# Latent attention of two transformer layers: outputs with tokens on the partitions, negated maxima, three score banks, the first head ahead of the values

## The chip, the core and the metric

The kernel runs on one core of a Trainium2 chip. Its engines are TensorE (PE in the profile, with PEld for the loading of stationary weights), VectorE (DVE), ScalarE (ACT), GpSimd (POOL) and SyncE (SP, which issues the transfers). Each engine runs its own queue in order and the queues meet at semaphores. The metric is the device time of one execution in microseconds, as the median of several runs.

## The reference, cut to what matters

Two layers (DEPTH = 2) run over 256 context and 256 latent tokens of width 1024. Each has a feed-forward part, three mixers side by side (differential attention, multi-head latent attention, a Fourier mix), a gated merge and a second feed-forward part. The change touches the latent attention, and in passing the differential one:

```python
scale = (MLA_NOPE + MLA_ROPE) ** -0.5                       # 96 ** -0.5
q = split_heads(rms_norm(pcq, q_norm_g) @ w_uq, 8, 96)      # 8 heads
kv = split_heads(rms_norm(pckv, kv_norm_g) @ w_ukv, 8, 128) # 64 of key, 64 of value
s = qn @ kn.T + qr @ kr.T                                    # 64 + 32 roped columns
p = softmax(s * scale)
out = p @ v                                                  # heads merged: 512 columns
```

Latent queries read all 512 keys, context queries the 256 context keys. In the second layer the context side isn't needed any more, so there are only latent queries. All is float32; the kernel splits both operands of a large product in a high and a low part and takes three products (hi x hi, hi x lo, lo x hi).

## The kernel before

The work of the five engines is written out by hand, each engine's order in its own function, with the same stage names on all: `norm_and_pair`, `ffn`, `diff_attention`, `between`, `mla_attention`, `fourier`, merge, output projection. Nothing is reordered by a scheduler. Features lie on the partitions and tokens in the free dimension. There are eight PSUM banks of 512 columns.

**Weights.** A weight tile is a "unit". SP loads it raw, ACT rounds it to the high part (L929), DVE subtracts to get the low part (L1351), PE uses both (L472 to L474). The high and low buffers hold two units, so unit u is rounded once unit u-2 is used up. `A_KVV` and `A_UK` are the places of the value units and of the eight per-head units in that order: before, both value units come first, then heads 0 to 7.

**Between.** After the differential attention PE still has Fourier projections (`F0`, `F1`), rows that spread the reciprocal norms (L525), and the value pieces `kvv0`, `kvv1` (L657 to L660). DVE scales the differential output by these rows (L1589), and ACT takes the values out of PSUM (L1064).

**A head's features** (`mla_head` on PE): 9 matmuls for the query (128x512 in layer 0, 128x256 in layer 1), 6 of 512 columns for the keys, into two banks. Then a chain over three engines: DVE turns the roped rows (`mla_rope`, L1580 to L1582), ACT copies out the high parts (`mla_qk`, L1168 and L1170) and rounds the next unit, DVE takes the low parts (L1652, L1654) and the next unit's low halves. Banks alternate (0 and 1, or 4 and 5), and so do the buffers `MQ` and `MK`.

**Items.** An item is one block of 128 queries of one head: 32 items in layer 0 (per head two with 512 keys, two with 256), 16 in layer 1 (per head two with 512 keys). The loop of `mla_attention` is software-pipelined over t:

- PE: scores of item t+1 (L795 to L797, into bank 2 or 3), transposes of the probabilities of item t-2 (L680, one bank), and after each pair of items their outputs (L688: values stationary, 64 columns; the transposed probabilities of both items stream, 256 columns); at set items the features of the head after next.
- DVE: maximum of item t (L1527), times -scale (L1528), reciprocal of the sum and scaling of the probabilities of item t-1 (L1545, L1547), copy of a pair's output (L1551), rope and low parts.
- ACT: exponential with the sum (L1035) of item t, which waits for the transposes of item t-2 since there are two probability buffers; `mla_qk` where due; copy of the transposes of item t-2 (L1043).

`mla_fill` says at which t a head's features come. After the loop ACT and DVE split the outputs `YM` (L1238, L1743), and the Fourier stage starts with L828 on PE once the last output is copied.

## Time and profile before

| | us |
|---|---|
| median of 3 runs | 2421.96 (2417.33 to 2422.12) |
| the profiled execution's own time | 2419.54 |
| its span in the profile | 2417.7 |
| latent attention of layer 0 in the span | 653.25 to 778.70 |
| latent attention of layer 1 in the span | 1981.30 to 2057.76 |

The profile is one execution; its times are positions in the span. "Idle before" is how long the engine stood before that instruction, with what released it. TensorE's granted clock has two levels, 1.2 and 2.4 GHz, and is given as a share of the higher one, so 0.84 over a stretch is a mixture. A float32 matmul stands in the records twice (two passes) and in the program once; the split products (high and low parts) and the transposes stand once. The layer's two stages above are some 8% of the span.

### The profile page before, as it was taken

The page shows a single profiled execution, that of the slowest core. Times are in us where ns is not written, and L with a number is a line of the kernel's source. Part 1 is how long each engine was busy: PE and PEld are TensorE (multiplying, and loading weights), DVE is VectorE, ACT ScalarE, POOL GpSimd, SP SyncE. Part 2 cuts the span into 40 slices and gives each one's busy share as a digit, 9 for nine tenths or more (in the row PEclk, how much of TensorE's full clock was granted, in tenths as well). Part 3 has the DMA queues.
Part 4 walks back from the last instruction along what each step waited for, and adds up shares of the span by engine and source line. Part 5 has one row for each costly group of instructions (what it writes and reads, how often), then busy time and mean ns, then how long its engine had stood idle before and what let it go on. Part 6 is the DMA issues. An engine that isn't in the chain of part 4 may idle for free.

```text
span 2417.7 us, 29423 instructions
## 1 busy us (share of the span) xinstructions
PE 2286.6 (95%) x12136; PEld 1887.5 (78%) x12136; DVE 1047.8 (43%) x1786; ACT 854.4 (35%) x1421; POOL 78.3 (3%) x82
## 2 busy tenths in 40 slices
PE   5999999998877999999999999999999987998998
PEld 3778877786755888777787787778887875998998
DVE  3333333565455233452233235233336656456554
ACT  3322222444334222342222234222234444445443
POOL 1000000000000000000000010000000000001001
PEclk8999999999888999999999999999999999998999
DMA  7443343511110222244434334433224211454453
GB/s 293 154 154 144 141 150 136 181 59 38 55 34 33 90 102 92 75 178 162 150 129 157 137 113 175 162 136 113 98 77 174 88 59 66 153 170 148 171 196 122
DMA packets 63620, 306.10 MB, mean 127 GB/s; under 512 B 6400, under 2 KB 12288, under 8 KB 39424
## 3 DMA queue, kind: packets, MB, share of 16 engines
q1 hardware_dynamic: 54272, 237.12, 27.9%
q10 hardware_dynamic: 9216, 67.11, 7.2%
q8 instruction: 96, 1.57, 0.3%
q14 instruction: 36, 0.29, 0.0%
HBM read 298.97 MB, written 5.24 MB: 126 GB/s over the span
## 4 chain that ended last, share of the span: by engine, by line
PE 68%; DVE 4%; ACT 1%; issue 1%; DMA 1%; POOL 0%; DVEq 0%; ACTq 0%
PE ps L472 19%; PE ps L473 19%; PE ps L474 19%; PE ps L688 2%; PE ps L494 2%; DVE w_lo L1351 1%; PE ps L680 1%; PE ps L795 1%; PE ps L507 1%; PE ps L525 1%; PE ps L657 0%; PE ps L837 0%; PE ps L659 0%; PE ps L660 0%; PE ps L839 0%
## 5 line engine op out<-in xcount | busy, mean ns | idle before, releaser
L1351 DVE TENSOR_TENSOR w_lo<-w_raw,w_hi 128x1024 fp32r<-128x1024 f32 (+5 forms) x516 | 513.5, 1003 | 822.4 <-ACT w_hi L929 821.3
L929 ACT CAST w_hi<-w_raw 128x1024 fp32r<-128x1024 f32 (+5 forms) x516 | 445.7, 871 | 1145.5 <-PE ps L474 1111.8
L472 PE MATMUL ps<-xn_hi,w_hi 128*128 128x512 f32 (+1 forms) x2208 | 802.1, 363 | 21.7 <-DVE xn_lo L1407 10.9
L473 PE MATMUL ps<-xn_hi,w_lo 128*128 128x512 f32 (+1 forms) x2208 | 790.6, 358 | 0.0
L474 PE MATMUL ps<-xn_lo,w_hi 128*128 128x512 f32 (+1 forms) x2208 | 790.3, 358 | 0.0
L472 PEld LDWEIGHTS ps<-xn_hi,w_hi 128*128 128x128 f32 x2208 | 421.4, 191 | 108.6 <-issue 44.8
L474 PEld LDWEIGHTS ps<-xn_lo,w_hi 128*128 128x128 f32 x2208 | 420.8, 191 | 61.3
L473 PEld LDWEIGHTS ps<-xn_hi,w_lo 128*128 128x128 f32 x2208 | 421.2, 191 | 57.9
L472 PE MATMUL ps<-split_scratch,w_hi 128*128 128x512 f32 (+1 forms) x976 | 351.9, 361 | 0.3 <-issue 0.2
L473 PE MATMUL ps<-split_scratch,w_lo 128*128 128x512 f32 (+1 forms) x976 | 349.7, 358 | 0.0
L474 PE MATMUL ps<-split_scratch,w_hi 128*128 128x512 f32 (+1 forms) x976 | 349.4, 358 | 0.0
L472 PEld LDWEIGHTS ps<-split_scratch,w_hi 128*128 128x128 f32 x976 | 185.8, 190 | 30.4 <-issue 4.0
L474 PEld LDWEIGHTS ps<-split_scratch,w_hi 128*128 128x128 f32 x976 | 185.2, 190 | 27.0
L473 PEld LDWEIGHTS ps<-split_scratch,w_lo 128*128 128x128 f32 x976 | 185.5, 190 | 25.9
L1478 DVE TENSOR_TENSOR scratch<-scratch,ps 128x512 f32<-128x512 f32 (+1 forms) x88 | 54.7, 621 | 229.8 <-PE ps L474 229.8
L1292 POOL TENSOR_TENSOR scratch<-scratch 128x512 f32<-128x512 f32 (+1 forms) x49 | 59.1, 1206 | 1720.3 <-ACT scratch L1027 1707.1
L1457 DVE SCALAR_TENSOR_TENSOR x_res<-ps,gate_half,x_res 128x256 f32<-128x256 f32 x136 | 60.6, 480 | 107.0 <-PE ps L474 106.9
L688 PE MATMUL ps<-scratch 128*64 128x256 f32 (+1 forms) x240 | 68.3, 430 | 2.4 <-issue 1.2
L494 PE MATMUL ps<-ada_w,c_columns 128*32 128x512 f32 x528 | 68.2, 627 | 0.3 <-DVE mods L1368 0.3
L1035 ACT ACTIVATE x_res<-ps,score_negmax 128x512 f32<-128x512 f32 (+1 forms) x48 | 29.6, 616 | 108.5 <-PE ps L680 62.4
L972 ACT ACTIVATE xn_hi<-scratch,mods,norm_scale 128x256 fp32r<-128x256 f32 x88 | 48.6, 595 | 41.0 <-DVE scratch L1395 40.9
L795 PE MATMUL ps<-split_scratch 96*128 96x512 f32 (+1 forms) x48 | 23.7, 495 | 41.1 <-ACT x_res L1035 30.9
(146 smaller groups left out, 1583.4 us busy)
## 6 DMA issues: line engine op xcount, KB each, us to landing
w_raw<-in_up SPq DMA_DIRECT2D x88, 1024.0 KB, 4.8
ada_w<-in_ada ACTq DMA_DIRECT2D x64, 1024.0 KB, 7.8
w_raw<-in_merge SPq DMA_DIRECT2D x48, 768.0 KB, 4.3
w_raw<-in_dn SPq DMA_DIRECT2D x32, 768.0 KB, 4.8
w_raw<-in_dn SPq DMA_DIRECT2D x32, 640.0 KB, 4.2
w_raw<-in_proj SPq DMA_DIRECT2D x20, 1024.0 KB, 4.8
w_raw<-in_wout SPq DMA_DIRECT2D x16, 512.0 KB, 3.7
scratch<-in_ada SPq DMA_DIRECT2D x6, 1024.0 KB, 7.3
```

The costliest lines, as they stand in the source:

```text
L472: nc.tensor.matmul(out, w_hi, hi, start=first, stop=False)
L473: nc.tensor.matmul(out, w_lo, hi, start=False, stop=False)
L474: return nc.tensor.matmul(out, w_hi, lo, start=False, stop=last)
L494: ins = nc.tensor.matmul(ps[32 * j:32 * j + 32, B_ADA, :], cz[:, 4 * h + j, :], home[:, 512 * j:512 * j + 512], start=(h == 0), stop=(h == 1),
L688: ins = nc.tensor.matmul(ps[rows, B_O, 0:256], Vt[:, kc, vcols], WT[:, g % 2, kc, :], start=(kc == 0), stop=(kc == nk // P - 1))
L795: nc.tensor.matmul(out, q_hi, k_hi, start=True, stop=False)
L929: nc.scalar.copy(wh[:, u % 2, h, 0:w], raw[:, u % RAW, h, 0:w]).then_inc(hi_ready, 1)
L972: ins = nc.scalar.activation(xnh[:, c, st], nx[:, c % 2, st], ACT.Identity, bias=mods[:, s_, t0 + c:t0 + c + 1], scale=amul[:, s_, c:c + 1])
L1292: nc.gpsimd.tensor_tensor(acc[:, cols], acc[:, cols], sq[:, j % 2, cols], ALU.add).then_inc(acc_ready, 1)
L1351: nc.vector.tensor_tensor(wl[:, u % 2, h, 0:w], raw[:, u % RAW, h, 0:w], wh[:, u % 2, h, 0:w].bitcast(F32), ALU.subtract).then_inc(split_r ...
L1457: ins = nc.vector.scalar_tensor_tensor(out=xt, in0=ps[:, 2 * (q % 2), st], scalar=g, in1=xt, op0=ALU.mult, op1=ALU.add)
L1478: nc.vector.tensor_tensor(ht[:, b, cols], sil[:, b, cols], ps[:, 2 * (q % 2) + 1, cols], ALU.mult).then_inc(psum_free, 1)
```

## The change

1. **Outputs with tokens on the partitions.** For each item, not for each pair, PE multiplies with the transposed probabilities stationary (128 columns) and the head's 64 value columns streaming. Result: 128 tokens x 64 in one of two banks. DVE multiplies it by the reciprocal sum while it copies it out to `YT`. The scaling of the probabilities (L1547) goes, and the transposes wait for the exponential alone. After the loop 16 (layer 0) or 8 (layer 1) new transposes turn `YT` back into four banks, from which ACT and DVE split the output.
2. **Negated maxima.** One reduction with a negated result replaces L1527 and L1528; the scale moves into the copy of the queries out of PSUM. This is done in the differential attention too.
3. **Three score banks and three probability buffers.** PE issues the scores two items ahead instead of one. All heads from 1 on use banks 0 and 1 for their features (head 0 the banks 4 and 5).
4. **First head ahead of the values.** Unit, features, rope and copies of head 0 come before the values in `between`. The features of heads 2 to 7 come one iteration earlier on PE, right behind the same scores as before but one item's transposes earlier. On ACT and DVE the head's steps are shifted against the items, and ACT's copy of transposes now precedes `mla_qk`.

```diff
-A_Q23, A_K23, A_V, A_L, A_F, A_KVV, A_UK = 2, 3, 4, 6, 9, 11, 13
+A_Q23, A_K23, A_V, A_L, A_F, A_KVV = 2, 3, 4, 6, 9, 12
+A_UK = [11, *range(14, 21)]
...
-            h, off = divmod(t + 1, per)
+            h, off = divmod(t + 2, per)
...
-                pe.wait_ge(ylo_ready, FREE_NX + done["chunk"] + KVC)
-                piece(l, "kvv0.0")
-                piece(l, "kvv0.1")
+                done["chunk"] += KVC + QC
+                pe.wait_ge(ylo_ready, FREE_NX + done["chunk"])
+                mla_head(l, 0)
                 row(B_TR, 2 * nt, cols)
                 row(B_O, 3 * nt, cols)
-                piece(l, "kvv1.0")
-                piece(l, "kvv1.1")
...
+                for name in ("kvv0.0", "kvv0.1", "kvv1.0", "kvv1.1"):
+                    piece(l, name)
...
+                def token_outputs(t):
+
+                    h, _, _, _, nk = items[t]
+                    pe.wait_ge(wt_ready, a0 + t + 1)
+                    if t >= 2:
+                        pe.wait_ge(o_ready, done["pair"] + t - 1)
+                    for kc in range(nk // P):
+                        ins = nc.tensor.matmul(ps[:, B_OT[t % 2], 0:MLA_VD], WT4[:, t % 4, kc, :],
+                                               Vt[:, kc, h * MLA_VD:(h + 1) * MLA_VD],
+                                               start=(kc == 0), stop=(kc == nk // P - 1))
+                    ins.then_inc(pv_done, 1)
...
+                scores(1)
                 for t in range(len(items) + 3):
-                    if t + 1 < len(items):
-                        scores(t + 1)
+                    if t + 2 < len(items):
+                        scores(t + 2)
...
+                for c in range(4):
+                    pe.wait_ge(o_ready, done["pair"] - (3 - c) * 2 * len(item_list(l, 1)[0]))
+                    for tk in range(cols.start, cols.stop, P):
+                        ins = nc.tensor.transpose(ps[:, B_Y[c], tk:tk + P], YT[:, tk // P, c * P:(c + 1) * P], ident[:])
+                    ins.then_inc(turned_back, 1)
...
-                link(nc.vector.reduce_max(mx[:, a % 2, 0:n], src, AX_X))
-                nc.vector.tensor_scalar(nm[:, a % 2, 0:n], mx[:, a % 2, 0:n], -scale, None, ALU.mult
+                nc.vector.tensor_reduce(nm[:, a % 4, 0:n], src, axis=AX_X, op=ALU.max, negate=True
                                         ).then_inc(negmax_ready, 1)
...
-            def mla_weights(a, t, nk):
-                dve.wait_ge(exp_done, a + 1)
-                b = a % 2
-                link(nc.vector.reciprocal(rr[:, b, 0:1], sm[:, b, 0:1]))
-                p = Pm[:, t % 2, 0:nk]
-                nc.vector.tensor_scalar(p, p, rr[:, b, 0:1], None, ALU.mult).then_inc(w_ready, 1)
...
-                nc.scalar.copy(MQ[0:MLA_QD, h % 2, 0, cols], ps[0:MLA_QD, b, cols])
+                nc.scalar.activation(MQ[0:MLA_QD, h % 2, 0, cols], ps[0:MLA_QD, b, cols], ACT.Copy, scale=MLA_QD ** -0.5)
...
                 for t in range(len(items) + 2):
                     if t < len(items):
-                        scores_exp(a0 + t, (B_S + t % 2,), [Pm[:, t % 2]], MLA_QD ** -0.5, items[t][4])
-                    if mla_fill(l, t - 1) is not None:
-                        mla_qk(l, mla_fill(l, t - 1))
+                        scores_exp(a0 + t, (B_S + t % 3,), [Pm[:, t % 3]], items[t][4], a0 + t - 2 if t >= 3 else 0)
...
+                        nc.scalar.copy(WT4[:, (t - 2) % 4, 0:nk // P, :],
+                                       ps[:, B_TR, 0:nk].rearrange("p (k n) -> p k n", n=P)).then_inc(wt_ready, 1)
+                    head = mla_fill(l, t - (2 if l < DEPTH - 1 else 1))
+                    if head is not None:
+                        mla_qk(l, head)
...
+                    if t >= 4:
+                        h, _, _, col, _ = items[t - 4]
+                        dve.wait_ge(dve_chain, inverted[t - 4])
+                        dve.wait_ge(pv_done, done["pair"] + t - 3)
+                        nc.vector.tensor_scalar(YT[:, col // P, h * MLA_VD:(h + 1) * MLA_VD],
+                                                ps[:, B_OT[t % 2], 0:MLA_VD],
+                                                rr[:, (a0 + t - 4) % 8, 0:1], None, ALU.mult).then_inc(o_ready, 1)
+                    if mla_fill(l, t - 1) is not None:
+                        mla_rope(l, mla_fill(l, t - 1))
+                    if mla_fill(l, t - 2) is not None:
+                        mla_qk(l, mla_fill(l, t - 2))
```

How the rows stand now, at three places in the middle of layer 1's latent attention. First TensorE, around one head's two items. Before (L795 to L797 scores, L680 transposes, L688 a pair's outputs, L472 the start of the next features):

```order
L795 MATMUL ps<-split_scratch 128x512
L796 MATMUL ps<-split_scratch 128x512
L797 MATMUL ps<-split_scratch 128x512
L680 MATMUL ps<-ident,x_res 128x128 x4
L688 MATMUL ps<-scratch 64x256 x4
L795 MATMUL ps<-split_scratch 128x512
L796 MATMUL ps<-split_scratch 128x512
L797 MATMUL ps<-split_scratch 128x512
L680 MATMUL ps<-ident,x_res 128x128 x4
L472 MATMUL ps<-split_scratch,w_hi 128x256
```

The same place of the changed kernel (L798 to L800 scores, L683 transposes, L809 one item's outputs, L476 the start of the next features):

```order
L798 MATMUL ps<-split_scratch 128x512
L799 MATMUL ps<-split_scratch 128x512
L800 MATMUL ps<-split_scratch 128x512
L683 MATMUL ps<-ident,x_res 128x128 x4
L809 MATMUL ps<-scratch 128x64 x4
L798 MATMUL ps<-split_scratch 128x512
L799 MATMUL ps<-split_scratch 128x512
L800 MATMUL ps<-split_scratch 128x512
L683 MATMUL ps<-ident,x_res 128x128 x4
L809 MATMUL ps<-scratch 128x64 x4
L476 MATMUL ps<-split_scratch,w_hi 128x256
```

Each item now has its own four outputs of 64 columns, and one set stands between the transposes and the next features.

Second, VectorE at the same place, from a head's rope to the next maximum. Before:

```order
L1580 TENSOR_TENSOR rope_tmp<-ps,rope_m 32x256
L1581 TENSOR_TENSOR ps<-ps,rope_m 32x256
L1582 TENSOR_TENSOR ps<-ps,rope_tmp 32x256
L1545 RECIPROCAL prob_rsum<-prob_sum 128x1
L1547 TENSOR_SCALAR x_res<-x_res,prob_rsum 128x512
L1551 COPY x_res<-ps 64x256
L1652 TENSOR_TENSOR split_scratch<-ps,split_scratch 96x256
L1654 TENSOR_TENSOR split_scratch<-ps,split_scratch 64x512
L1351 TENSOR_TENSOR w_lo<-w_raw,w_hi 128x384
L1351 TENSOR_TENSOR w_lo<-w_raw,w_hi 128x256
L1527 TENSOR_REDUCE score_max<-ps 128x1
L1528 TENSOR_SCALAR score_negmax<-score_max 128x1
```

Of the changed kernel:

```order
L1599 TENSOR_TENSOR rope_tmp<-ps,rope_m 32x256
L1600 TENSOR_TENSOR ps<-ps,rope_m 32x256
L1601 TENSOR_TENSOR ps<-ps,rope_tmp 32x256
L1554 TENSOR_REDUCE score_negmax<-ps 128x1
L1692 RECIPROCAL prob_rsum<-prob_sum 128x1
L1699 TENSOR_SCALAR x_res<-ps,prob_rsum 128x64
L1673 SCALAR_TENSOR_TENSOR split_scratch<-ps,split_scratch 96x256
L1676 TENSOR_TENSOR split_scratch<-ps,split_scratch 64x512
L1378 TENSOR_TENSOR w_lo<-w_raw,w_hi 128x384
L1378 TENSOR_TENSOR w_lo<-w_raw,w_hi 128x256
L1554 TENSOR_REDUCE score_negmax<-ps 128x1
```

A maximum moved in between the rope and the low parts, the scaling of the probabilities (L1547) is gone, and the output's scaling (L1699) stands where the pair's copy was.

Third, ScalarE at the same place. Before (L1035 exponential, L1168 and L1170 the head's high parts, L929 rounding, L1043 copy of transposes):

```order
L1035 ACTIVATE x_res,prob_sum<-ps,score_negmax 128x512
L1168 CAST split_scratch<-ps 96x256
L1170 CAST split_scratch<-ps 64x512
L929 CAST w_hi<-w_raw 128x384
L929 CAST w_hi<-w_raw 128x256
L1043 COPY scratch<-ps 128x4x128
```

Of the changed kernel (L1056 exponential, L1208 copy of transposes, L1191 and L1193 the high parts, L950 rounding):

```order
L1056 ACTIVATE x_res,prob_sum<-ps,score_negmax 128x512
L1208 COPY scratch<-ps 128x512
L1191 ACTIVATE split_scratch<-ps 96x256
L1193 CAST split_scratch<-ps 64x512
L950 CAST w_hi<-w_raw 128x384
L950 CAST w_hi<-w_raw 128x256
```

The copy of the transposes moved ahead of the head's high parts.

## Rows read from the trace of the kernel before

**Rows 1.** The page's first line: the span.
```profile
span 2417.7 us, 29423 instructions
```

**Rows 2.** Busy time by engine, clock, DMA in both latent attention stages.
```profile
core 0: us, PE busy (x) PEld busy (x) DVE busy (x) ACT busy (x) POOL busy (x), PEclk, DMA share, GB/s
653.25:778.70 125.45, 94.19 (x379) 64.25 (x378) 69.44 (x194) 46.81 (x125) 0.00 (x0) 0.84 0.12 39
1981.30:2057.76 76.46, 55.98 (x266) 39.82 (x267) 49.40 (x123) 32.09 (x77) 0.00 (x0) 0.91 0.21 69
```

**Rows 3.** Timeline of PE, one head's period in layer 1.
```profile
start us, us, engine line op out<-in xcount [idle before <-releaser]
1998.21 0.36 PE L472 MATMUL ps<-split_scratch,w_hi 128*128 128x256 f32 x1
...
2000.75 0.40 PE L795 MATMUL ps<-split_scratch 96*128 96x512 f32 x1
...
2001.45 0.60 PE L680 MATMUL ps<-ident,x_res 128*128 128x128 f32 x4
2001.98 1.94 PE L688 MATMUL ps<-scratch 128*64 128x256 f32 x8
2005.36 0.50 PE L795 MATMUL ps<-split_scratch 96*128 96x512 f32 x1 [1.44 <-DVE split_scratch L1654]
...
2006.51 0.36 PE L472 MATMUL ps<-split_scratch,w_hi 128*128 128x256 f32 x1
```

**Rows 4.** Timeline of DVE in the same period.
```profile
2000.00 0.43 DVE L1580 TENSOR_TENSOR rope_tmp<-ps,rope_m 32x256 f32<-32x256 f32 x1
...
2001.60 0.49 DVE L1547 TENSOR_SCALAR x_res<-x_res,prob_rsum 128x512 f32<-128x512 f32 x1
2003.96 0.42 DVE L1551 COPY x_res<-ps 64x256 f32<-64x256 f32 x1 [1.87 <-PE ps L688]
...
2004.63 0.67 DVE L1654 TENSOR_TENSOR split_scratch<-ps,split_scratch 64x512 fp32r<-64x512 f32 x1
2005.23 0.88 DVE L1351 TENSOR_TENSOR w_lo<-w_raw,w_hi 128x384 fp32r<-128x384 f32 x2
2006.03 0.68 DVE L1527 TENSOR_REDUCE score_max<-ps 128x1 f32<-128x512 f32 x1
2006.74 0.15 DVE L1528 TENSOR_SCALAR score_negmax<-score_max 128x1 f32<-128x1 f32 x1
```

**Rows 5.** Timeline of ACT in the same period.
```profile
2002.15 0.69 ACT L1035 ACTIVATE x_res<-ps,score_negmax 128x512 f32<-128x512 f32 x1 [2.27 <-PE ps L680]
...
2003.08 0.58 ACT L1170 CAST split_scratch<-ps 64x512 fp32r<-64x512 f32 x1
...
2004.27 0.58 ACT L1043 COPY scratch<-ps 128x512 f32<-128x512 f32 x1
```

**Rows 6.** Timeline of PE in layer 0: starts of heads 2 and 7, one wait between.
```profile
665.12 0.78 PE L472 MATMUL ps<-split_scratch,w_hi 128*128 128x512 f32 x1
...
692.39 0.58 PE L795 MATMUL ps<-split_scratch 96*128 96x256 f32 x1 [2.75 <-ACT x_res L1035]
...
694.18 1.97 PE L688 MATMUL ps<-scratch 128*64 128x256 f32 x4
...
746.34 0.48 PE L472 MATMUL ps<-split_scratch,w_hi 128*128 128x512 f32 x1
```

**Rows 7.** Timeline of PE, the third item's scores, layer 0, then layer 1.
```profile
659.54 0.58 PE L795 MATMUL ps<-split_scratch 96*128 96x256 f32 x1 [4.74 <-ACT x_res L1035]
...
1987.88 0.77 PE L795 MATMUL ps<-split_scratch 96*128 96x512 f32 x1 [4.97 <-ACT x_res L1035]
```

**Rows 8.** Timeline of DVE in layer 0, scaling of the differential output.
```profile
643.48 1.62 DVE L1589 SCALAR_TENSOR_TENSOR scratch<-scratch,gain_sub,ps 128x512 f32<-128x512 f32 x2
```

**Rows 9.** Timeline of PE, layer 1: start of head 7, an output at the end.
```profile
2031.69 0.36 PE L472 MATMUL ps<-split_scratch,w_hi 128*128 128x256 f32 x1
...
2050.65 3.39 PE L688 MATMUL ps<-scratch 128*64 128x256 f32 x8
```

**Rows 10.** Timeline of PE: two-column float32 matmuls with 128 stationary columns.
```profile
602.84 1.84 PE L516 MATMUL ps<-mean_weights,x_res 128*128 128x2 f32 x16
```

**Rows 11.** Who waited for whom on PE, 512 to 602 us (differential attention, layer 0).
```profile
PE ps L710 <- ACT scratch L1035: 8.3, 6, 1.6
```

More of the change, by code:

```diff
@@ L458, in _ @@
         def _(pe):
-            done = dict(norm=0, group=0, chunk=0, item=0, pair=0, head=0, four=0)
+            done = dict(norm=0, group=0, chunk=0, item=0, pair=0, head=0, four=0, weights=0)
             def half(u, h, i=0, per=0):
@@ L1235, in _ @@
                 mla_attention(l)
[L1236 removed]
                 for c in range(4):
[L1238 removed]
+                    act.wait_ge(turned_back, 4 * l + c + 1)
+                    nc.scalar.copy(YMh[:, c, cols], ps[:, B_Y[c], cols]).then_inc(ymhi_ready, 1)
                 act.wait_ge(ydlo_ready, DIFF_HEADS * (l + 1))
```

169 lines of the change are left out of this document (85 added, 84 removed).

## The prediction

> **What bounds the kernel now.** I read the stages' windows first, then the timelines of PE, DVE and ACT side by side over one head's period, then the two ends of each stage. Almost everything outside the latent attention is untouched, so the question is what the two stages of 125.45 and 76.46 us hold [rows 2]. PE is busy for 94.19 and 55.98 us of them, so it waits 31.3 and 20.5 us. The clock shows 0.84 and 0.91: with two levels that is 32% and 18% of the time at 1.2 GHz, 40 and 14 us, in which some 20 and 7 us of full-speed work are lost. No other engine is near its limit (DVE 69 of 125 us). So each stage is bound by a chain that winds through PE, ACT and DVE once per head, with PE waiting at one point of it.
>
> In layer 1 the period is 2006.51 - 1998.21 = 8.30 us [rows 3]. PE's own part: features 2.54, scores 0.70, transposes 0.53, a pair's outputs 1.87, scores 0.80 after the wait, transposes 0.35; that is 6.8, and it waits 1.44 for the low half of the keys (L1654). Behind this stand, on DVE, the copy of the pair's output, which itself waited for PE's outputs, and the low parts; on ACT the exponential, which had waited for the transposes, since there are two probability buffers [rows 4, 5]. So the pair's 1.87 us of outputs and the exponential lie on the chain. In layer 0 the five periods from head 2 to head 7 take (746.34 - 665.12)/5 = 16.24 us; the long wait there (2.75) ends with an exponential [rows 6].
>
> **PE's work.** The 80 output matmuls of 256 columns become 160 of 64 columns, 160 records become 320. Eight old records took 1.87 us, 0.24 each [rows 3]. For a new record the nearest row has 128 stationary columns and streams two: 16 in 1.84 us, and with the last one's tail taken off 0.106 each [rows 10]; upwards 128 streamed columns (a transpose, 0.11 to 0.13) [rows 3] bound it. I take 0.107: 34 us for 38 before, 0.86 plus some 0.1 of turnaround per item of 512 keys. Added are the 24 transposes back: at 0.115 each they are 1.8 us in layer 0 and 0.9 in layer 1, all in the open at the stage's end. The sum on PE is near zero; what counts is the order.
>
> Here one rule of the Trainium skill speaks against this reading. TensorE: Matmul & The Clock Gate, section Back-to-back issue gap, lists 1 to 64 streamed columns at about 25 ns. By that the 320 records would be an estimated 8 us; the two-column row above has 0.106, so the stationary load sets it here, and I go by the row.
>
> **The period in layer 1, walked from the start of a head's features.** Query half 1.14 (2.54 less six wide records of 0.23), rope on DVE 1.4, done at 2.6, early enough. On PE: features 2.54, scores 3.24, transposes 3.77. ACT's copy of them now stands ahead of the head's high parts: 0.1 to wake, 0.48 to the next start, then the query copy 0.3 (as an activation with a scale; between 0.25 and 0.4) and the keys 0.58 [rows 5]: 5.2. The exponential (0.88 with its sum) is off this path. DVE's waiting instruction here is the query's low part; queued behind it are the splits and the next maximum. Low parts 0.33 and 0.67: 6.2. PE wakes at 6.25: scores 0.80, transposes 0.53, outputs 0.95, which now stand ahead of the features: 8.55. Before: 8.30. The scaling that goes (L1547, 0.49) [rows 4] and the second step of the maximum (0.15, some 0.08 of spacing) are already off this path, as is the new output copy (64 columns, between 0.16 and 0.42, I take 0.25). So the period is **not** shortened: four periods from head 3 to head 7 took (2031.69 - 1998.21)/4 = 8.37 and will take 8.55, -0.7 us in all.
>
> **The period in layer 0** in the same way, with 512 wide queries: query half 2.1, features 3.5, scores 4.2, transposes 4.7, outputs 5.65, scores of 256 keys 6.1, their transposes 6.4. ACT: copy to 6.85, high parts to 7.9. DVE: low parts 0.6 and 0.67, the splits 0.88, which stand ahead of the maximum, then 0.68 [rows 4]: 10.6. Exponential 11.45, PE's scores 12.25, transposes 12.8, outputs 13.2. PE's own work up to that wait ends at 8.55, so it waits 2.9. At full clock that is 13.2, where before it is 16.24 less 2.6 us of lost clock (32% of it at half speed), 13.6. The wait stays about as long as the 2.75 before, after which the clock was at 1.2 GHz (L688 at 0.43 per record) [rows 6], so I leave 2.0 us of loss in it: 15.2, a gain of 1.0 per period, **5 us** in all (from -1 to +14).
>
> **The starts.** Layer 1: PE stood 4.97 us before the third item's scores, and head 2's features came after [rows 7]. Now head 0 is worked out behind `F1.1`, and head 1's chain alone is in front. It costs a wait: DVE can take head 0's rope only after the scaling of the differential output (0.82 a head) [rows 8], ACT's `mla_qk` of head 0 stands ahead of the value copies, and the second value unit is rounded after it. Walked, PE waits 1.9 us before `kvv1` in layer 1 and 2.7 in layer 0. Then in layer 1: features of head 1 end at 1982.9, low parts at 1985.4, features of head 2 start at 1986.1, its chain meets no transposes yet, and head 3 starts at 1992.6 instead of 1998.21 [rows 3]: **+5.6 us**. In layer 0, PE is stopped in the third iteration by the first exponential, near 660.6, and head 2 starts at 662.7 at full clock, 664.5 with half-speed stretches, instead of 665.12 [rows 6], with one item's transposes (0.5) still to do: **+1 us** (-1 to +2).
>
> **The ends.** Layer 1 from head 7's features to the Fourier stage took 2057.76 - 2031.69 = 26.07 us [rows 2, 9], with three waits and outputs at half speed (3.39 instead of 1.94). Now: 6.25 to the last head's scores, then 1.3 of scores, twice 0.5 and 0.95 with them, four times 1.45 and one last output: 11.2; copy and transposes back 1.3: 18.7. With 1.5 for the clock 20.2: **+5.9 us** (+2 to +8). Layer 0: 778.70 - 746.34 = 32.36; now 11.4, 12.2, 0.9 of wider splits, 0.9 of small waits, 2.3 for the turning back, and 2.2 of clock: 29.9, **+2.5** (0 to +5). The Fourier stage finds ScalarE's high parts done while PE transposes: +0.5 in each layer (0 to +0.7). In the differential attention 0.1 off each of six waits [rows 11]: +0.5, with 0 below.
>
> **The sum.** Layer 0: 1 + 5 + 2.5 = 8.5. Layer 1: 5.6 - 0.7 + 5.9 = 10.8. Others 1.5. Together 20.8 us. The profiled execution took 2419.54 (span 2417.7) [rows 1]; its counterpart would be 2398.7. The median of runs lies 2.4 above it, so the median goes from 2421.96 to **2401**, -0.9%. A measurement of this kernel can tell about 0.2%, 5 us.
>
> **The rivals.**
> (a) *The clock falls more often.* An output now streams 64 columns in the time of 128 loaded ones, next to the wait of each period; the clock was low after waits of 2.75. For it: layer 1's waits grow from 1.44 to 1.7 and what stands ahead of them streams less. Against: in layer 1 the clock held through its waits of 1.44 (all periods of 8.3 to 8.4). If layer 1's periods and end ran half their 55 us at 1.2 GHz, that costs some 14 us net of waits, and layer 0 at 0.70 instead of 0.84 another 12: 5 us **slower**, 2427. It decides from 21 us of lost clock on. 13%, of which 9 slower and 4 within 0.2%.
> (b) *Only the ends gain.* The chain is as long in both layers, since DVE's splits and low parts stand ahead of the maximum; the new wait before `kvv1` takes the starts' gain. 2.5 + 5.9 less small losses: 4 to 12 us, 2414. 21%, 14 of it faster by over 0.2%.
> (c) *Layer 0 runs at full clock*: periods of 13.2 add 10, the end 2, the start 2: 2387. 12%.
> (d) *Outputs cost by streamed columns.* A quarter of the old 0.24 is 0.06 per record: 0.38 us less per 512-key item on the path. In layer 1 that is one item in each of five periods and seven at the end (4.6), in layer 0 half an item a period and some five at the end (3): 8 us more, 2393. The two-column row speaks against it. 2%. By the 25 ns of the Trainium skill (the page and section named above) it would be an estimated 14 us more.
> The forecast, a gain of 12 to 28, has 52%.
>
> **How the numbers follow.** Faster by over 0.2%: 52 + 14 + 12 + 2 = 80%; within 0.2%: 7 + 4 = 11%; slower 9%. The range of 2386 to 2421 leaves out most of (a), (d), and the weakest of (b).
>
> **What would show it.** Right: periods of about 8.5 us in layer 1 and 15 in layer 0; PE waiting before the first scores of a new head, for L1676 in layer 1 and for the exponential in layer 0; output records at 0.107; 1.9 and 2.7 us of waiting before `kvv1`; the last part of layer 1 some 6 us shorter. Wrong: periods that differ from these by over 1 us, outputs that cost by their 64 columns, a clock under 0.84 in either stage, or a rope in `between` that holds PE longer than walked.

## The result, and the profile after

| | before | after |
|---|---|---|
| median of 20 runs each, us | 2420.72 (2417.11 to 2424.33) | 2416.81 (2409.32 to 2422.53) |
| ratio of after to before | | 0.9983, 95% interval 0.9975 to 0.9991 |
| span of the profiled execution, us | 2417.7 | 2407.5 |

The change makes the kernel about 4 us faster (0.16%). The forecast was 20.8. The measured time lies in the stated range, and its category is "within 0.2%", which had 11%. The profiled execution of after (2409.32 us) is the fastest of its twenty, so its span shows a gain of 10.2 us. A second profile of the same kernel (**after_again**, below) had a span of 2413.3 and stands nearer the median. Both are read here.

The page's first line of after, answering to [rows 1]:

```profile
span 2407.5 us, 29746 instructions
```

The windows of the two latent-attention stages, of after, then of after_again. The columns are those of [rows 2]: stretch, its length, busy time and count of PE, PEld, DVE, ACT and POOL, then the granted clock and the DMA share. A stage goes from the first scores to the first Fourier product. The first scores stand at another place of the program than before, so lengths are compared with [rows 2] only roughly, but clocks well.

```profile
655.22:772.52 117.30, 92.54 (x491) 81.81 (x490) 53.31 (x145) 48.14 (x127) 0.00 (x0) 0.81 0.13 41
1976.93:2047.21 70.28, 59.27 (x340) 53.35 (x339) 39.69 (x97) 32.94 (x78) 0.00 (x0) 0.85 0.21 68
```

```profile
658.90:781.59 122.69, 98.77 (x492) 87.85 (x490) 53.52 (x145) 48.79 (x127) 0.00 (x0) 0.77 0.12 39
1983.60:2058.10 74.50, 63.85 (x339) 57.10 (x338) 39.92 (x98) 32.99 (x78) 0.00 (x0) 0.79 0.21 69
```

The clock fell from 0.84 and 0.91 before to 0.81 and 0.85, and to 0.77 and 0.79 in the second profile. That is the first clue: PE waits less than before (117.3 - 92.5 = 24.8 us in layer 0 for 31.3), DVE is busy for 53 us instead of 69, and yet most of the gain is missing.

The timeline of PE in layer 1, after, shows where it happens. It answers to [rows 3]:

```profile
1992.95 0.50 PE L798 MATMUL ps<-split_scratch 96*128 96x512 f32 x1 [1.63 <-DVE split_scratch L1676]
...
1994.18 1.00 PE L809 MATMUL ps<-scratch 128*128 128x64 f32 x8
1994.99 0.36 PE L476 MATMUL ps<-split_scratch,w_hi 128*128 128x256 f32 x1
...
2001.31 0.50 PE L798 MATMUL ps<-split_scratch 96*128 96x512 f32 x1 [1.63 <-DVE split_scratch L1676]
...
2002.88 1.81 PE L809 MATMUL ps<-scratch 128*128 128x64 f32 x8
2004.44 0.56 PE L476 MATMUL ps<-split_scratch,w_hi 128*128 128x256 f32 x1
```

The first eight output records take 1.00 us, about 0.107 each with the last one's tail taken off: the forecast duration. The wait ahead of the scores is 1.63, the forecast one, for the forecast instruction. But after the next wait of the same length the same eight records take 1.81 us, and the features that follow start at 0.56 instead of 0.36: PE runs at 1.2 GHz. From there each period up to head 7 has a stretch at half speed, and 8.36 us (1986.63 to 1994.99) become 9.45 to 9.73. In after_again all four periods have one, and their mean is 9.9.

In layer 0 the wait of each period is the forecast one too, and the clock is at 1.2 GHz behind it (the feature record takes 0.77 us instead of the 0.48 that [rows 6] show at 746.34). After:

```profile
676.79 0.47 PE L798 MATMUL ps<-split_scratch 96*128 96x512 f32 x1 [3.17 <-ACT x_res L1056]
...
678.89 0.77 PE L476 MATMUL ps<-split_scratch,w_hi 128*128 128x512 f32 x1
```

### The profile page after: what moved, and what is told of

Same layout as the page of the kernel before. It is cut to its first block, busy times and chain, and to the rows that moved or that the text cites. A ratio compares the mean times of both kernels' runs of the same rounds, so it can differ in the third digit from the quotient of the medians.

```text
span 2407.5 us, 29746 instructions
## 1 busy us (share of the span) xinstructions
PE 2290.9 (95%) x12320; PEld 1921.7 (80%) x12320; DVE 1018.5 (42%) x1690; ACT 855.6 (36%) x1421; POOL 78.1 (3%) x82
## 4 chain that ended last, share of the span: by engine, by line
PE 69%; DVE 3%; ACT 1%; issue 1%; DMA 1%; POOL 0%; DVEq 0%; ACTq 0%
PE ps L476 20%; PE ps L477 19%; PE ps L478 19%; PE ps L498 2%; PE ps L809 1%; PE ps L683 1%; DVE w_lo L1378 1%; PE ps L511 1%; PE ps L529 1%; PE ps L798 1%; PE ps L858 0%; PE ps L860 0%; PE ps L849 0%; PE ps L691 0%; PE ps L661 0%
## 5 line engine op out<-in xcount | busy, mean ns | idle before, releaser
L950 ACT CAST w_hi<-w_raw 128x1024 fp32r<-128x1024 f32 (+5 forms) x516 | 445.4, 871 | 1146.8 <-PE ps L478 1102.7
L476 PE MATMUL ps<-xn_hi,w_hi 128*128 128x512 f32 (+1 forms) x2208 | 803.3, 364 | 21.1 <-DVE xn_lo L1434 10.9
L476 PEld LDWEIGHTS ps<-xn_hi,w_hi 128*128 128x128 f32 x2208 | 421.9, 191 | 108.4 <-issue 44.8
L476 PE MATMUL ps<-split_scratch,w_hi 128*128 128x512 f32 (+1 forms) x976 | 355.1, 364 | 0.0
L476 PEld LDWEIGHTS ps<-split_scratch,w_hi 128*128 128x128 f32 x976 | 188.2, 193 | 29.9 <-issue 3.4
L478 PEld LDWEIGHTS ps<-split_scratch,w_hi 128*128 128x128 f32 x976 | 187.0, 192 | 27.6
L798 PE MATMUL ps<-split_scratch 96*128 96x512 f32 (+1 forms) x48 | 22.3, 465 | 35.6 <-ACT x_res L1056 24.6
L1208 ACT COPY scratch<-ps 128x512 f32<-128x512 f32 (+1 forms) x48 | 24.7, 514 | 84.2 <-PE ps L683 84.2
L1509 DVE TENSOR_TENSOR split_scratch<-scratch,split_scratch 128x512 fp32r<-128x512 f32 (+1 forms) x88 | 54.4, 618 | 0.0
```

Source lines behind the costliest of these rows:

```text
L476: nc.tensor.matmul(out, w_hi, hi, start=first, stop=False)
L478: return nc.tensor.matmul(out, w_hi, lo, start=False, stop=last)
L798: nc.tensor.matmul(out, q_hi, k_hi, start=True, stop=False)
L950: nc.scalar.copy(wh[:, u % 2, h, 0:w], raw[:, u % RAW, h, 0:w]).then_inc(hi_ready, 1)
L1509: nc.vector.tensor_tensor(hl[:, fl, cols], ht[:, b, cols], hh[:, fl, cols].bitcast(F32), ALU.subtract).then_inc(h_ready, 1)
```

## The account by sections of the program

To compare kernels I cut each latent attention at events that all of them have: the second spreading of reciprocal norms in `between` (L525 before, at 631.22 and 1965.24; L529 after, at 630.60 and 1957.69), the features of head 2 (layer 0) or head 3 (layer 1), the features of head 7, and the first Fourier product. "Start", "heads" (five periods in layer 0, four in layer 1) and "end" lie between. All in us, one profiled execution each, differences of start times in PE's timeline; the forecast line is the one before less the forecast gains.

| kernel | L0 start | L0 heads | L0 end | L1 start | L1 heads | L1 end |
|---|---|---|---|---|---|---|
| before | 33.9 | 81.2 | 32.4 | 33.0 | 33.5 | 26.1 |
| forecast | 32.9 | 76.2 | 29.9 | 27.4 | 34.2 | 20.2 |
| after | 33.1 | 76.4 | 32.5 | 28.9 | 37.2 | 23.4 |
| after_again | 33.9 | 77.6 | 37.4 | 28.6 | 39.7 | 23.9 |
| wide_out | 33.4 | 75.5 | 29.4 | 28.6 | 33.5 | 17.9 |
| after_fill | 33.9 | 66.4 | 25.6 | 28.7 | 33.5 | 17.8 |
| before_fill | 33.9 | 71.3 | 30.0 | 33.5 | 33.5 | 22.8 |
| wide_head0_late | 30.7 | 76.6 | 28.2 | 27.9 | 33.4 | 17.9 |
| wide_one_ahead | 32.5 | 75.0 | 29.5 | 27.6 | 26.1 | 17.4 |
| narrow_one_ahead | 32.5 | 74.9 | 38.2 | 27.7 | 26.1 | 17.4 |
| wide_reordered | 33.9 | 56.0 | 23.9 | 30.1 | 27.5 | 16.6 |
| narrow_reordered | 33.3 | 55.8 | 32.2 | 30.1 | 27.5 | 16.5 |
| wide_both | 31.8 | 57.3 | 25.8 | 26.6 | 26.6 | 17.2 |
| narrow_both | 31.8 | 57.3 | 30.1 | 27.6 | 26.6 | 17.1 |

Outside these sections executions of the same code differ too. The first 50 us of a profile ended up to 6 us apart from kernel to kernel, and a stretch of layer 0 ahead of the latent attention, the same in all, took 21.1 us at a clock of 0.84 in some traces and 17.9 at 1.00 in others. So spans of single profiles are not compared below, but medians and sections. Differences between batches of runs are taken by the ratios.

## The experiments

All ratios are against the kernel before, measured beside it on the same chip. Filler products write results that nobody reads. The "wide" outputs compute 64 columns of a neighbouring head besides their own; those are not read either.

### The change once more

**after_again** is the change as it is.

> The changed kernel itself, for a second trace: the execution profiled first took 2409 us, the median of its runs is 2417. Theory C (clock): the missing 8 us are stretches of TensorE at 1.2 GHz in the two latent attention stages, which differ from execution to execution; so a trace that takes longer shows the same waits (3.17 us per head in layer 0, 1.63 in layer 1) and a lower granted clock there. Theory W (waits): the waits themselves are longer in most executions, or the time goes in another stage. Time expected by both: 2417 us, ratio to before 0.998.

Measured: 2415.49 us (2409.57 to 2420.75), ratio 0.9983 (0.9974 to 0.9993). The small gain is repeatable.

### The same outputs, streaming 128 columns

**wide_out** takes two heads' values in each output product and reads one head's half. Nothing else is touched but the copy out of PSUM, which picks that head's half (its line isn't shown): same instructions, same waits.

```diff
-                        ins = nc.tensor.matmul(ps[:, B_OT[t % 2], 0:MLA_VD], WT4[:, t % 4, kc, :],
-                                               Vt[:, kc, h * MLA_VD:(h + 1) * MLA_VD],
+                        ins = nc.tensor.matmul(ps[:, B_OT[t % 2], 0:2 * MLA_VD], WT4[:, t % 4, kc, :],
+                                               Vt[:, kc, (h // 2) * 2 * MLA_VD:(h // 2 + 1) * 2 * MLA_VD],
```

> The changed kernel with one edit: each output matmul streams 128 value columns (two heads) instead of 64 and half of the result is not read; the records should still take 0.107 us each, being bound by the load of 128 stationary columns. Theory C in the form that the 64-column outputs make the clock fall: layer 1's periods stay at 8.4 us instead of 9.9, granted clock there over 0.95, 6 to 10 us faster than the change (about 2409). Theory W, or C with the waits alone as cause: the same time as the change within 2 us (2415 to 2419).

Measured: 2393.66 us (2389.81 to 2398.36), ratio 0.9892 (0.9877 to 0.9907): 22 us less than after_again beside it, by doing twice the arithmetic in the outputs, and more than twice the 6 to 10 us that I had expected. Its windows of the two stages:

```profile
656.40:768.60 112.20, 88.02 (x491) 77.03 (x490) 52.62 (x144) 48.24 (x127) 0.00 (x0) 0.85 0.13 43
1972.54:2034.73 62.19, 51.81 (x339) 45.47 (x338) 40.02 (x98) 33.05 (x78) 0.00 (x0) 0.97 0.24 80
```

And its timeline of PE in layer 1:

```profile
1998.07 0.50 PE L798 MATMUL ps<-split_scratch 96*128 96x512 f32 x1 [1.57 <-DVE split_scratch L1676]
...
1999.30 1.06 PE L809 MATMUL ps<-scratch 128*128 128x128 f32 x8
```

Eight records take 1.06 us instead of 1.00, and all of that is the last one's tail: twice the columns cost nothing per record. The wait is the same to 0.06 us. What differs is the clock, 0.97 instead of 0.85 or 0.79 in layer 1. The table shows the price of the 64 columns: in layer 1 3.8 and 6.3 us in the heads and 5.5 and 6.0 in the end (the two profiles of the change), in layer 0's end 3.1 and 8.0.

Layer 0's five middle periods are another case. The windows of those five periods of the kernel before, of after and of wide_out:

```profile
665.12:746.34 81.22, 64.30 (x258) 44.45 (x256) 44.99 (x126) 29.90 (x80) 0.00 (x0) 0.84 0.12 39
663.67:740.07 76.40, 59.62 (x318) 52.03 (x316) 34.90 (x94) 30.60 (x81) 0.00 (x0) 0.84 0.13 42
663.70:739.22 75.52, 58.97 (x318) 51.42 (x316) 34.90 (x94) 30.60 (x81) 0.00 (x0) 0.84 0.12 43
```

Beside waits of about 3 us the clock falls with 256, 64 and 128 streamed columns alike. What the 64 columns cost, they cost in layer 1 and in the end of layer 0.

### Filler products in PE's waits

**after_fill** puts unused 128x512 products where PE waits for a new head: nine in layer 0, six in layer 1. **before_fill** does the same at the waits of the kernel before, with nine and five. The edit of after_fill:

```diff
+                def filler(n, bank):
+                    for _ in range(n):
+                        nc.tensor.matmul(ps[:, bank, :], CKh[:, 0, 0:P], CKh[:, 0, :], start=True, stop=True)
...
+                    fill = h >= 2 and items[t - 1][0] != h
+                    if fill and l == 1:
+                        pe.wait_ge(exp_done, a0 + t - 2)
+                        filler(FILLER[1], B_S + t % 3)
                     if t == 0 or items[t - 1][0] != h:
                         pe.wait_ge(q_ready, done["head"] + h + 1)
+                    if fill and l == 0:
+                        filler(FILLER[0], 0)
```

> The changed kernel with matmuls of no use (512 columns, results never read) put into PE's wait ahead of each new head's first scores: 9 in layer 0 behind the wait for the head's low parts, 6 in layer 1 ahead of that wait; they fit into the waits of 3.17 and 1.63 us at full clock. Theory C: the clock stays at 2.4 GHz, layer 1's periods 8.4 and layer 0's 13.3 us, together 12 to 20 us faster than the change (2397 to 2405). Theory W: no gain, or up to 5 us slower, as filler that runs over the wait delays the scores.

> The kernel before with the same filler: 9 matmuls of 512 columns in layer 0's wait per head (2.75 us) behind the wait for the next head's low parts, 5 in layer 1's (1.44 us). Theory C: layer 0's periods shrink from 16.2 to under 15 us and its clock rises from 0.84 to over 0.92, 5 to 12 us faster than before (2409 to 2416); layer 1 hardly changes, being at full clock in its periods. Theory W: no gain or slower.

Measured: after_fill 2384.94 us (2381.87 to 2386.72), ratio 0.9854 (0.984 to 0.9867); before_fill 2406.03 (2402.88 to 2407.67), ratio 0.994 (0.9928 to 0.9952). The windows of after_fill, then of before_fill:

```profile
661.06:760.86 99.80, 89.38 (x546) 77.08 (x545) 52.68 (x144) 48.24 (x127) 0.00 (x0) 0.97 0.14 48
1964.58:2026.86 62.28, 59.89 (x375) 51.55 (x374) 40.03 (x98) 33.06 (x78) 0.00 (x0) 0.97 0.24 81
```

```profile
655.83:768.95 113.12, 95.31 (x434) 66.25 (x432) 68.87 (x194) 46.88 (x125) 0.00 (x0) 0.95 0.13 43
1972.63:2046.35 73.72, 61.47 (x298) 44.03 (x297) 49.40 (x123) 32.15 (x77) 0.00 (x0) 0.95 0.21 71
```

Work that nobody needs makes the changed kernel 31 us faster and the old one 13, in the changed kernel well above the 12 to 20 that I had expected. With the clock held up in both, the change is worth 2406.0 - 2384.9 = 21 us, with an uncertainty of about 4 by the two intervals. That is the gain of the chain and the order; what the kernel keeps of it without fillers is 4. The other 17 us are taken back by the clock. The full-clock walk of layer 0 is borne out as well: 66.4 / 5 = 13.3 us a period in after_fill (12.85 in the three middle ones), where the prediction's walk gave 13.2. For the kernel before it is not: the prediction put its period at full clock at 13.6, and before_fill takes 71.3 / 5 = 14.3. So at full clock the change is worth 1.0 us a period and not 0.4.

**wide_fill** has both, the wide outputs and the fillers.

> Both edits that raised the clock together: outputs that stream 128 columns, and filler matmuls in the waits (9 in layer 0, 6 in layer 1). Theory S (only the streamed columns and the filler's activity count, and at full clock nothing is left to win): the same as the filler alone, 2385 within 3 us, periods of 12.9 us in layer 0 and 8.35 in layer 1. Rival (each edit removes other half-speed stretches, since the filler doesn't reach the start and the end of the stages): 3 to 8 us below the filler alone, 2377 to 2382.

Measured: 2385.89 us (2381.44 to 2386.99), ratio 0.9858 (0.9843 to 0.9872), the same as with the fillers alone. So the wide outputs act on the clock: where it is already held up they give nothing that the 3 us of error let one see.

### Head 0 behind the values again

**wide_head0_late** undoes the fourth part of the change in wide_out: both value units and pieces first, then heads 0 and 1, on all engines.

```diff
-A_Q23, A_K23, A_V, A_L, A_F, A_KVV = 2, 3, 4, 6, 9, 12
-A_UK = [11, *range(14, 21)]
+A_Q23, A_K23, A_V, A_L, A_F, A_KVV = 2, 3, 4, 6, 9, 11
+A_UK = [*range(13, 21)]
...
-                mla_head(l, 0)
                 row(B_TR, 2 * nt, cols)
...
+                mla_head(l, 0)
                 mla_head(l, 1)
```

> The change with 128-column outputs and head 0 moved back behind the values (order of units, features and copies as before the change). The forecast of the starts: head 0 ahead of the values is worth 5.6 us in layer 1 and 1 us in layer 0, so this is 5 to 8 us slower than with it (2399 to 2402), with a wait of some 5 us before the first scores' successors in layer 1 and without the waits of 2.6 and 2.1 us before the second value unit. Rival (the new waits before the values give it all back): within 2 us of 2394.

Measured: 2390.91 us (2386.45 to 2394.42), ratio 0.9887 (0.987 to 0.9903), against 0.9892 with head 0 in front. The fourth part is worth nothing that these runs can tell; in layer 0's start the profile is even 2.7 us shorter with head 0 late (30.7 for 33.4). The start of layer 1 is 27.9 us with head 0 late and 28.6 with head 0 in front, against 33.0 before. So that start did become 4 to 5 us shorter, but for another reason. Before, the third item's scores waited 4.97 us for the first exponential [rows 7], since they went into the first of two score banks. With three banks layer 1's scores don't wait for it, whichever way head 0 stands, and not in wide_one_ahead below either, which has three banks and one item of lead. No run takes out the third bank alone, so this is read from the traces. In layer 0 the first exponential still stops PE: the 3.67 us below, 4.20 in wide_head0_late. What head 0 in front saves is paid again ahead of the second value piece, where PE waits as forecast. The timeline of PE in after, layer 0 and layer 1:

```profile
648.84 0.35 PE L661 MATMUL ps<-w_hi,split_scratch 128*128 128x256 f32 x1 [2.64 <-DVE w_lo L1378]
...
660.79 0.58 PE L798 MATMUL ps<-split_scratch 96*128 96x256 f32 x1 [3.67 <-ACT x_res L1056]
663.67 0.78 PE L476 MATMUL ps<-split_scratch,w_hi 128*128 128x512 f32 x1
...
1970.02 0.35 PE L661 MATMUL ps<-w_hi,split_scratch 128*128 128x256 f32 x1 [2.07 <-DVE w_lo L1378]
...
1986.63 0.36 PE L476 MATMUL ps<-split_scratch,w_hi 128*128 128x256 f32 x1
```

### Scores one item ahead instead of two

**wide_one_ahead** undoes the second item of lead in wide_out; the three banks and all else stay.

```diff
                 scores(0)
-                scores(1)
                 for t in range(len(items) + 3):
-                    if t + 2 < len(items):
-                        scores(t + 2)
+                    if t + 1 < len(items):
+                        scores(t + 1)
```

> The change with 128-column outputs and the scores issued one item ahead instead of two (the third score bank loses its use). Theory K (the period is set by the chain features, rope, transposes, high parts, low parts, next scores; the lead of the scores takes no part in it in layer 1): layer 1's periods stay within 0.5 us of 8.35, and the total within 6 us of 2394. Rival (the lead of two is what pays): 15 us or more slower than with two ahead (over 2409).

Measured: 2384.63 us (2382.89 to 2386.82), ratio 0.9856 (0.9842 to 0.9871), 9 us **less** than two ahead. I had not expected this. Its timeline of PE in layer 1, from one head's features to the next:

```profile
1992.02 0.36 PE L476 MATMUL ps<-split_scratch,w_hi 128*128 128x256 f32 x1
...
1994.57 0.40 PE L798 MATMUL ps<-split_scratch 96*128 96x512 f32 x1
...
1996.52 0.48 PE L798 MATMUL ps<-split_scratch 96*128 96x512 f32 x1
...
1997.74 1.06 PE L809 MATMUL ps<-scratch 128*128 128x128 f32 x8
1998.55 0.36 PE L476 MATMUL ps<-split_scratch,w_hi 128*128 128x256 f32 x1
...
2001.10 0.40 PE L798 MATMUL ps<-split_scratch 96*128 96x512 f32 x1
```

No wait is left: the period is 6.53 us, PE's own work. The features of a head stand at the same place in the loop as in the change. With two items of lead, one item's work (2.2 us) stands between the end of a head's features and its first scores, and then PE waits 1.57 us for the low parts. With one item of lead these scores come an iteration later, behind two items' work and the next head's features: the features of 1992.02 end at 1994.7 and are wanted at 2001.10. The second item of lead had used up that slack. This is the four periods' 7.3 us (33.45 to 26.11); layer 0's periods, which wait for something else, hardly move.

**narrow_one_ahead** is the change with its 64 columns and the same edit. It tells two readings of the clock apart: W, that 64 columns lower it only beside a wait, and C, that they do so by themselves.

> The change itself with its 64-column outputs, but scores one item ahead instead of two, so that each head's features have one item more in front of the scores that need them. With 128-column outputs this order ran at 2384.6 us and TensorE waited nowhere in the middle of layer 1 (period 6.54 instead of 8.37). Theory W (64-column outputs lower the clock only beside a wait of TensorE): the loss goes in layer 1, where no wait is left, and stays in layer 0, whose waits of 3.0 are still there: 2385 to 2391 us, periods of layer 1 at 6.5 with output records at 0.107. Theory C (64-column outputs lower the clock by themselves, wherever they stand): layer 1 falls to 1.2 GHz in its outputs as in the change, periods of 8 to 10 us, 2398 to 2404.

Measured: 2394.81 us (2389.62 to 2398.61), ratio 0.9891 (0.9873 to 0.9909). Its windows, and two lines of its PE timeline in layer 1:

```profile
659.27:778.75 119.48, 96.46 (x491) 85.69 (x490) 53.89 (x145) 48.83 (x127) 0.00 (x0) 0.77 0.12 40
1985.85:2037.79 51.94, 49.06 (x340) 43.67 (x338) 39.29 (x97) 32.52 (x78) 0.00 (x0) 1.00 0.28 92
```

```profile
2004.55 1.00 PE L809 MATMUL ps<-scratch 128*128 128x64 f32 x8
...
2006.57 1.00 PE L809 MATMUL ps<-scratch 128*128 128x64 f32 x8
```

Layer 1 runs at a clock of 1.00 with 64-column outputs, and PE waits nowhere in its middle: W holds there and C falls. By the ratios this kernel is 8 us behind its wide twin, and in the profiles that is all in layer 0's end, 38.2 us against 29.5. The total lies above the 2385 to 2391 of W, because I had put only 3.7 us there. The last wait in layer 0 is 4 us long, and after it come short items without features. The PE timeline of narrow_one_ahead and then of wide_one_ahead at that place:

```profile
755.43 1.09 PE L683 MATMUL ps<-ident,x_res 128*128 128x128 f32 x4 [3.95 <-ACT scratch L1207]
...
773.74 1.81 PE L809 MATMUL ps<-scratch 128*128 128x64 f32 x8
```

```profile
757.65 1.09 PE L683 MATMUL ps<-ident,x_res 128*128 128x128 f32 x4 [3.97 <-ACT scratch L1207]
...
761.12 1.06 PE L809 MATMUL ps<-scratch 128*128 128x128 f32 x8
```

With 64 columns PE is still at 1.2 GHz 18 us after the wait. With 128 columns it starts at 1.2 GHz too, and is back at 2.4 GHz with the output records of 761.12. The window of narrow_one_ahead from that wait to the Fourier stage:

```profile
755.43:778.75 23.32, 23.30 (x104) 22.35 (x105) 7.07 (x22) 8.70 (x23) 0.00 (x0) 0.50 0.08 30
```

PE is busy for 23.30 of 23.32 us and never leaves 1.2 GHz. So W needs an addition: a wait makes the clock fall, but once it was low no further wait was needed to keep it there.

### VectorE and ScalarE in the order of the chain

The walks of the prediction had DVE take a head's low parts and weight splits ahead of the next maximum, which starts the exponential that PE waits for. **wide_reordered** (on top of wide_out) moves, in layer 0, the next maximum in front of them. In both layers it also puts them in front of the reciprocal and the copy of the output, and in layer 1 ScalarE's high parts in front of its copy of the transposes (not shown). In layer 1 the next maximum stays behind them.

```diff
                     if t < len(items):
                         negmax(a0 + t, (B_S + t % 3,), items[t][4])
+                    if mla_fill(l, t - (3 if l < DEPTH - 1 else 2)) is not None:
+                        mla_qk(l, mla_fill(l, t - (3 if l < DEPTH - 1 else 2)))
...
-                    if mla_fill(l, t - 2) is not None:
-                        mla_qk(l, mla_fill(l, t - 2))
```

> The change with 128-column outputs and another order on DVE and ACT: on DVE the next item's maximum stands ahead of the head's low parts and splits (layer 0, one iteration later) and the low parts ahead of the output copy (both layers); in layer 1 ACT takes the head's high parts ahead of the copy of the transposes. Theory K: the wait per head falls from 3.2 to about 1 us in layer 0 and from 1.6 to near 0 in layer 1: periods of 11 to 12 and of 7 us, 15 to 25 us faster than wide_out (2369 to 2379). Rival (another wait takes the place, such as the copy of the transposes, now late): periods fall by less than half of that, 2385 or more.

Measured: 2363.04 us (2358.74 to 2366.05), ratio 0.9765 (0.9751 to 0.978), 31 us below wide_out, where I had expected 15 to 25. The windows:

```profile
661.33:748.98 87.65, 76.68 (x492) 67.74 (x490) 51.75 (x144) 47.52 (x127) 0.00 (x0) 0.96 0.17 54
1951.20:2006.12 54.92, 52.17 (x339) 45.32 (x338) 38.96 (x98) 33.06 (x78) 0.00 (x0) 0.97 0.27 87
```

And PE in layer 0, one period apart, where the change waits 3.17 us and wide_out 3.12:

```profile
690.42 0.47 PE L798 MATMUL ps<-split_scratch 96*128 96x512 f32 x1 [0.98 <-ACT x_res L1056]
...
701.19 0.47 PE L798 MATMUL ps<-split_scratch 96*128 96x512 f32 x1 [0.98 <-ACT x_res L1056]
```

The wait goes from 3.1 to 0.98 us, the period from 15.1 to 11.2 (10.77 in its middle), and with the shorter wait the clock holds: a shorter chain and a higher clock come from one edit. By the sections layer 0 gives 24.5 of the gain (the maximum's new place and the output copy's together) and layer 1, with its own reordering, 5.8.

**narrow_reordered**, **wide_both** and **narrow_both** are the three other combinations: the same order with 64 columns, and both column counts with scores one item ahead as well.

> The change itself with its 64-column outputs, with VectorE's next maximum moved ahead of the low parts of a head, and in layer 1 ScalarE's high parts ahead of its copy of the transposes; with 128-column outputs this gave 2363.0. Theory W (columns matter only beside waits, here at most 1 to 1.7 us in layer 0 and near nothing in layer 1): 2362 to 2368 us, layer 0 at periods of 10.8. Theory C (columns by themselves): the 22 us that 128 columns gave in the change are lost here too, 2380 to 2386.

> 128-column outputs, the reordered VectorE and ScalarE of the 2363.0 kernel, and scores one item ahead. Expected if both edits work on the chain of a head: in layer 1 the period goes from 6.8 to the 6.54 of the one-ahead kernel (four to five periods, 1.3 us) and its start has no waits before the second head's scores (1 to 2 us): 2358 to 2362. Expected if the second item ahead is needed in layer 0 once VectorE's order is mended: layer 0's period rises above 10.8 by the exponential that the next scores no longer cover (about 0.9 us each of seven): 2366 to 2370.

> As the kernel before in this list, with the change's 64-column outputs. Theory W: within 3 us of it. Theory C: 15 to 22 us above it.

Measured: narrow_reordered 2367.11 us (2362.0 to 2370.78), ratio 0.9772 (0.9754 to 0.9789). wide_both **2360.28** us (2356.47 to 2364.32), ratio 0.9748 (0.973 to 0.9766). narrow_both 2369.54 (2362.51 to 2371.19), ratio 0.978 (0.9761 to 0.98). By the ratios the 64 columns, which cost 22 us in the change, cost 2 us in the reordered kernel (inside the error) and 8 with one item ahead as well. So narrow_reordered is as W said; narrow_both lies between W's 3 us and C's 15. The loss that is left sits in layer 0's end again (32.2 against 23.9, 30.1 against 25.8). In the profiles of the reordered pair that is 8.3 us, more than the ratios of the runs show. The two edits of the order don't add up: each removes layer 1's wait, and in layer 0 one item of lead gives 2.1 us in the start and costs 1.4 in the heads and 1.9 in the end. wide_both has the lowest median of all, but its interval overlaps that of wide_reordered. By their ratios they are 61 and 57 us below the kernel before, and 57 and 53 below the change.

## Why the prediction was wrong

The chain, the instruction times and the new waits came out nearly as forecast. The clock did not, and rival (a) took back most of the gain.

- **PE's work: right.** An output record takes about 0.107 us, the value taken from the two-column row [rows 10]. Rival (d), cost by streamed columns, is out, and with it the 25 ns that the Trainium skill (TensorE: Matmul & The Clock Gate, section Back-to-back issue gap) lists for 1 to 64 streamed columns as the gap of isolated products, without a budget for loading weights: by that eight records would be an estimated 0.2 us, the trace has 1.00. And 64 or 128 columns cost the same per record.
- **The period in layer 1: right at full clock, wrong in the kernel.** 8.36 in its one undisturbed period and in wide_out, for 8.55. In after the mean of the four is 37.2 / 4 = 9.3, and 9.9 in after_again. The failed step is here: the sum has no term for the clock in layer 1's periods, on the argument that "in layer 1 the clock held through its waits of 1.44". It held with outputs that streamed 256 columns. With 64 the periods lost 3.8 and 6.3 us against wide_out. I wrote down that the new outputs stream less, and gave it 13%.
- **The period in layer 0: right, the gain in part by luck.** 76.4 / 5 = 15.3 for 15.2, with waits of 3.17 us for the forecast 2.9. The 2.0 us of loss left in it is what after_fill gives back: 13.3. But the forecast took its gain of 1.0 as 0.4 of chain and 0.6 of clock. By the filled pair it is 1.0 of chain (14.3 to 13.3) and nothing of clock, which stood at 0.84 before and after.
- **The starts: total near, reason wrong.** In after layer 1 gained 4.0 of 5.6 and layer 0 0.8 of 1 (4.4 and nothing in after_again). The waits ahead of `kvv1` are 2.07 and 2.64 us for 1.9 and 2.7. But wide_head0_late has the same gain in layer 1 without head 0 in front; by the traces the third score bank brings it.
- **The ends: right at full clock.** Layer 1's took 17.9 in wide_out, for 18.7 at full clock. The term "1.5 for the clock" was mis-sized: it was 5.5 and 6.0. In layer 0 the forecast 29.9 is met by 29.4 in wide_out, but not by 32.5 and 37.4 in the change: "2.2 of clock" was 7 to 12 against the 25.6 of after_fill.
- **The sum.** In the profiled execution layer 0 gave 5.6 of 8.5 us, layer 1 3.0 of 10.8, and the rest 1.6 of 1.5. In after_again the two layers' sections together took 1.1 us longer than before, and the rest of the span was 5.5 shorter; so where the 4 us of the medians come from is not shown. The filled pair, 21 us apart, shows that the chain had a gain of the size that was forecast. That it meets the 20.8 so closely is luck in part: the forecast was for kernels without filler and had clock terms in it. What it did not have is one common cause, the clock behind the narrower outputs: wide_out, which removes nothing else, gives 22 us.
- **Rival (a)** had the mechanism and its deciding point, a further 21 us of lost clock; the wide outputs give 22 back, of which the forecast had allowed 3.7 in the two ends, and the outcome, 4 us faster, stands near that point. The loss lay less in layer 0 than the rival had it (a clock of 0.81 and 0.77 there, for 0.70). Its case "within 0.2%" had 4%. The trace of before held the reasons for more: it showed PE at 1.2 GHz in layer 1's end [rows 9], as it did behind the waits of 2.75 us in layer 0 [rows 6], and the change left both with a wait and with narrower work behind it.
- **Rival (b)** named the place where the kernel could be improved, DVE's splits and low parts ahead of the maximum. wide_reordered is 31 us faster with this mended in layer 0, and with the other moves named above; no run has the maximum's move alone.

Not settled: why, beside the same wait of 1.6 us, 128 streamed columns keep the clock up and 64 let it fall. The runs show that they do and what it costs, not the cause. Nor does a run take the token outputs, the negated maxima or the three banks of the change by themselves.

## What to carry to other kernels

A forecast of a chain needs a second one for the clock: where a change makes TensorE stream fewer columns next to its waits, price what follows the wait at 1.2 GHz too, in a case like this one up to the next stage of wide work. To find out what an edit is worth by itself, hold the clock up in both kernels with unused products in the waits; if the filled pair differs and the plain one doesn't, the clock has the difference. The best cure here wasn't filler but the wait itself: put the producer of what TensorE waits for first on its engine, and put as many items as possible between a stage's features and their first use. A longer software lead can take this slack away.

## What the runs showed of the hardware

- At the same instructions, waits and time per record, outputs of 128 streamed columns instead of 64 raised the granted clock in layer 1 from 0.85 and 0.79 to 0.97, and made the kernel 22 us faster. With layer 1's waits gone, 64 columns ran there at 1.00. In layer 0's middle, with waits of 3.1 us, the clock was 0.84 with either.
- Once low, the clock stayed at 0.50 (1.2 GHz) for 23.3 us in which TensorE was busy for 23.30 (narrow_one_ahead, end of layer 0: 64-column outputs, transposes, scores). With 128-column outputs it was back 3.5 us after the same wait.
- Eight records with 128 stationary and 64 streamed columns took 1.81 us at 1.2 GHz and 1.00 at 2.4 GHz.
- Waits of 1.63 us were enough to lose the clock in layer 1 when 64-column products stood beside them. The same wait had passed once without a loss (1992.95), and cost one in the next period (2001.31). What decides between the two no run shows.
- The Trainium skill (TensorE: Matmul & The Clock Gate, section HAM oscillation) tells of a loop whose bursts of products are shorter than the waits between them, so that each burst begins at the low clock, and advises restructuring so that TensorE stays busy. Here the waits were the shorter part, 3.1 of 15.1 us, and the clock fell all the same. The advice held: with waits of 0.98 to 1.73 the period became 11.2, and the clock of the stage went from 0.85 to 0.96.
